# FoX scores of a hybrid trunk layer: forget bias as one contraction of split parts, causal bias in one pass, weight splits and score maxima ahead of the GLA gate chain

### What does this kernel compute?

```python
def fox_mixer(q, k, v, f_logit, f_b):                 # 4 heads of 128, S = 256
    ...
    log_f = jax.nn.log_sigmoid(f_logit + f_b)
    F = jnp.cumsum(log_f, axis=1).transpose(0, 2, 1)  # (B, heads, S)
    for i in range(S // FOX_BLOCK):                   # blocks of 128 queries
        lo, hi = i * FOX_BLOCK, (i + 1) * FOX_BLOCK
        s = jnp.einsum('bhqd,bhkd->bhqk', qh[:, :, lo:hi], kh[:, :, :hi])
        s = s + F[:, :, lo:hi, None] - F[:, :, None, :hi]
        p = jax.nn.softmax(jnp.where(mask, s, -jnp.inf), axis=-1)
        outs.append(jnp.einsum('bhqk,bhkd->bhqd', p, vh[:, :, :hi]))

def gla_mixer(q, k, v, g, a_low, w2, b2, norm_g):
    log_a = jax.nn.log_sigmoid(a_low @ w2 + b2) / 16
    cum = jnp.cumsum(heads(log_a), axis=3)            # within chunks of 64
    q_dec, k_inv, k_end = qh * exp(cum), kh * exp(-cum), kh * exp(last - cum)
    ...
```

### What does the change do?

The bias becomes one contraction over 128 rows. `bias_q` holds F rounded to fp32r (rows 0 to 3), the remainder (rows 32 to 35) and ones (rows 64 to 67 and 96 to 99). `bias_k` holds ones in each head's own row for the first two groups, and minus the two parts of F for the last two; GpSimd lays down what is constant. The causal bias is multiplied with fp32r copies. The three tiles lie in storage that is free at that time. On VectorE, `split_lo(15)`, the maxima and the normalization of the probabilities move ahead of most of the GLA gate chain, and `split_lo(16)` into it; on ScalarE `split_hi(15)` and the exponentials of the scores move likewise. TensorE's order is as it was.

```diff
--- before.py
+++ after.py
@@ -157,6 +157,13 @@
         x_lo = [same_place("x_lo_first", "mixT", 0, [P, KD, T]), same_place("x_lo_then", "hT", 0, [P, KD, T])]
         w_split = same_place("w_split", "wbuf", 0, [P, 3, 2, HALF])
 
+        ident_r = same_place("ident_r", "mixT", 11 * T, [P, P])
+        causal_r = same_place("causal_r", "mixT", 11 * T + P, [P, P])
+
+
+        bias_k = same_place("bias_k", "mixT", 0, [P, FH, T])
+        bias_q = same_place("bias_q", "mixT", 10 * T, [P, T])
+
         zneg = k_inv
         zln = gk
 
@@ -221,6 +228,8 @@
         f_abs = sem("f_abs")
         f_ln = sem("f_ln")
         F_made = sem("F_made")
+        F_hi_made = sem("F_hi_made")
+        bias_begun = sem("bias_begun")
         z_done = sem("z_done")
         z_abs = sem("z_abs")
         z_ln = sem("z_ln")
@@ -491,6 +500,17 @@
             nc.gpsimd.memset(chunk_causal[0:CHUNK, CHUNK:P], 0.0)
             nc.gpsimd.tensor_copy(count[:, :], count_i).then_inc(consts_made, 1)
 
+            pool.wait_ge(x_lo_moved, 1)
+            nc.gpsimd.memset(bias_k[:, :, :].bitcast(F32), 0.0)
+            nc.gpsimd.tensor_copy(ident_r[:, :], ident[:, :])
+            nc.gpsimd.tensor_copy(causal_r[:, :], causal_bias[:, :])
+            step(nc.gpsimd.memset(bias_q[:, :].bitcast(F32), 0.0))
+            for r in (0, 32):
+                step(nc.gpsimd.tensor_copy(bias_k[r:r + FH, :, :],
+                                           ident[r:r + FH, r:r + FH].unsqueeze(2).to_broadcast([FH, FH, T])))
+            step(nc.gpsimd.memset(bias_q[64:64 + FH, :].bitcast(F32), 1.0))
+            nc.gpsimd.memset(bias_q[96:96 + FH, :].bitcast(F32), 1.0).then_inc(bias_begun, 1)
+
             pool.wait_ge(w_free[0], FRONT_USES[0])
             nc.gpsimd.memset(glog, -3e38)
             nc.gpsimd.memset(selwT[NARROW], 0.0)
@@ -591,14 +611,10 @@
             link(nc.scalar.activation(zneg, zneg, ACT.Exp))
             nc.scalar.activation(zneg, zneg, ACT.Ln, bias=1.0).then_inc(z_ln, 1)
 
+            split_hi(15)
             act.wait_ge(cum_made, 1)
             nc.scalar.activation(k_inv, cum, ACT.Exp, scale=1.0 / GATE_NORM).then_inc(grown, 1)
             nc.scalar.activation(decay[:, :], last[:, :], ACT.Exp, scale=1.0 / GATE_NORM)
-            act.wait_ge(used, 1)
-            nc.scalar.activation(k_inv, cum, ACT.Exp, scale=-1.0 / GATE_NORM).then_inc(grown, 1)
-            act.wait_ge(used, 2)
-            nc.scalar.activation(cum, cum, ACT.Exp, scale=1.0 / GATE_NORM).then_inc(grown, 1)
-            split_hi(15)
             for t in range(TT):
                 read_proj(fox_v[:, t, :])
 
@@ -609,7 +625,11 @@
                     nc.scalar.activation(probs[:, h, lo:lo + n], bank[4 + h][:, lo:lo + n], ACT.Exp,
                                          bias=nmax[:, TT * h + t:TT * h + t + 1],
                                          accum_out=psum_row[:, TT * h + t:TT * h + t + 1]).then_inc(exp_made, 1)
+            act.wait_ge(used, 1)
+            nc.scalar.activation(k_inv, cum, ACT.Exp, scale=-1.0 / GATE_NORM).then_inc(grown, 1)
             split_hi(16)
+            act.wait_ge(used, 2)
+            nc.scalar.activation(cum, cum, ACT.Exp, scale=1.0 / GATE_NORM).then_inc(grown, 1)
             split_hi(17)
             for t in range(TT):
                 read_proj(gla_v[:, t, 0:COLS])
@@ -843,7 +863,21 @@
             dve.wait_ge(consts_made, 2)
             link(V.memset(F_rows[:, 1, :], 1.0))
             link(V.tensor_tensor_scan(F_rows[:, 0, :], F_rows[:, 1, :], ftmp[0:FH, 0:T], 0.0, ALU.mult, ALU.add))
-            V.tensor_scalar(F_rows[:, 1, :], F_rows[:, 0, :], -1.0, None, ALU.mult).then_inc(F_made, 1)
+            dve.wait_ge(bias_begun, 1)
+            V.tensor_copy(bias_q[0:FH, :], F_rows[:, 0, :]).then_inc(F_hi_made, 1)
+            dve.wait_ge(F_hi_made, 1)
+            V.tensor_tensor(bias_q[32:32 + FH, :], F_rows[:, 0, :], bias_q[0:FH, :].bitcast(F32),
+                            ALU.subtract).then_inc(F_hi_made, 1)
+            heads = ident[0:FH, 0:FH].unsqueeze(2).to_broadcast([FH, FH, T])
+            V.scalar_tensor_tensor(bias_k[64:64 + FH, :, :],
+                                   bias_q[0:FH, :].bitcast(F32).unsqueeze(1).to_broadcast([FH, FH, T]), -1.0, heads,
+                                   ALU.mult, ALU.mult)
+            dve.wait_ge(F_hi_made, 2)
+            V.tensor_copy(F_rows[:, 1, :], bias_q[32:32 + FH, :].bitcast(F32)).then_inc(F_hi_made, 1)
+            dve.wait_ge(F_hi_made, 3)
+            V.scalar_tensor_tensor(bias_k[96:96 + FH, :, :],
+                                   F_rows[:, 1, :].unsqueeze(1).to_broadcast([FH, FH, T]), -1.0, heads,
+                                   ALU.mult, ALU.mult).then_inc(F_made, 1)
             dve.wait_ge(proj_read, 6 * CC)
             V.tensor_scalar(fq, fq, float(DH) ** -0.5, None, ALU.mult).then_inc(fq_scaled, 1)
             split_lo(14)
@@ -855,38 +889,36 @@
                                            0.0, ALU.mult, ALU.add)
             link(ins)
             V.tensor_copy(last[:, :], cum.rearrange("p (n c) -> p n c", c=CHUNK)[:, :, CHUNK - 1]).then_inc(cum_made, 1)
-
-
+            split_lo(15)
+
+            for h in range(FH):
+                dve.wait_ge(scores_done, h + 1)
+                for t in range(TT):
+                    lo, n = (0, P) if t == 0 else (P, 2 * P)
+                    V.tensor_reduce(nmax[:, TT * h + t:TT * h + t + 1], bank[4 + h][:, lo:lo + n], AX_X, ALU.max,
+                                    negate=True).then_inc(max_made, 1)
             dve.wait_ge(grown, 1)
             V.scalar_tensor_tensor(gq, gq, float(P) ** -0.5, k_inv, ALU.mult, ALU.mult).then_inc(used, 1)
+            for h in range(FH):
+                dve.wait_ge(exp_made, TT * (h + 1))
+                link(V.reciprocal(rinv[:, TT * h:TT * h + 2], psum_row[:, TT * h:TT * h + 2]))
+                for t in range(TT):
+                    lo, n = (0, P) if t == 0 else (P, 2 * P)
+                    ins = V.tensor_scalar(probs[:, h, lo:lo + n], probs[:, h, lo:lo + n],
+                                          rinv[:, TT * h + t:TT * h + t + 1], None, ALU.mult)
+                ins.then_inc(probs_made, 1)
+
             dve.wait_ge(grown, 2)
             dve.wait_ge(cum_made, 1)
             V.tensor_tensor(k_inv, k_inv, gk, ALU.mult).then_inc(gla_ready, 1)
             V.tensor_tensor(cum.rearrange("p (n c) -> p n c", c=CHUNK),
                             last[:, :].unsqueeze(2).to_broadcast([P, H * NCH, CHUNK]),
                             cum.rearrange("p (n c) -> p n c", c=CHUNK), ALU.subtract).then_inc(used, 1)
+            split_lo(16)
             dve.wait_ge(gla_ready, 1)
             dve.wait_ge(grown, 3)
             V.tensor_tensor(gk, gk, cum, ALU.mult).then_inc(gla_ready, 1)
-            split_lo(15)
-
-            for h in range(FH):
-                dve.wait_ge(scores_done, h + 1)
-                for t in range(TT):
-                    lo, n = (0, P) if t == 0 else (P, 2 * P)
-                    V.tensor_reduce(nmax[:, TT * h + t:TT * h + t + 1], bank[4 + h][:, lo:lo + n], AX_X, ALU.max,
-                                    negate=True).then_inc(max_made, 1)
-            for h in range(FH):
-                dve.wait_ge(exp_made, TT * (h + 1))
-                link(V.reciprocal(rinv[:, TT * h:TT * h + 2], psum_row[:, TT * h:TT * h + 2]))
-                for t in range(TT):
-                    lo, n = (0, P) if t == 0 else (P, 2 * P)
-                    ins = V.tensor_scalar(probs[:, h, lo:lo + n], probs[:, h, lo:lo + n],
-                                          rinv[:, TT * h + t:TT * h + t + 1], None, ALU.mult)
-                ins.then_inc(probs_made, 1)
-
             conv(2)
-            split_lo(16)
             for h in range(FH):
                 dve.wait_ge(probs_turned, h + 1)
                 V.tensor_copy(probsT[:, h, :], bank[4 + h][:, 0:3 * P]).then_inc(probsT_made, 1)
@@ -1332,16 +1364,14 @@
             pe.wait_ge(fq_scaled, 1)
             pe.wait_ge(F_made, 1)
             for h in range(FH):
-                pick = ident[0:FH, h:h + 1]
                 for t in range(TT):
                     lo, n = (0, P) if t == 0 else (P, 2 * P)
                     dst = bank[4 + h][:, lo:lo + n]
                     q = fq[:, h * T + t * P:h * T + (t + 1) * P]
                     mm(dst, q, fk[:, h * T:h * T + n], start=True, stop=False)
-                    mm(dst, F_rows[:, 0, t * P:(t + 1) * P], pick.to_broadcast([FH, n]), start=False, stop=False)
-                    mm(bank[4 + h][:, lo + n - P:lo + n], ident[:, :], causal_bias[:, :], start=False,
+                    mm(bank[4 + h][:, lo + n - P:lo + n], ident_r[:, :], causal_r[:, :], start=False,
                        stop=False, skip_group_check=True)
-                    ins = mm(dst, pick.to_broadcast([FH, P]), F_rows[:, 1, 0:n], start=False, stop=True)
+                    ins = mm(dst, bias_q[:, t * P:(t + 1) * P], bias_k[:, h, 0:n], start=False, stop=True)
```

(13 more changed lines are left out.)

### What did one profiled run look like?

How to read it: one execution, slowest core, us unless ns; L and a number is a source line. 1 busy time by engine, 2 the same in 40 slices (tenths; PEclk the granted TensorE clock), 3 DMA queues, 4 the chain that set the end, 5 groups by cost and what they waited for, 6 DMA issues and landing times.

```text
span 1387.8 us, 21415 instructions
## 1 busy us (share of the span) xinstructions
PE 1177.9 (85%) x8102; PEld 665.1 (48%) x8103; DVE 516.3 (37%) x898; ACT 278.5 (20%) x379; POOL 5.2 (0%) x24
## 2 busy tenths in 40 slices
PE   5599999999999887787779899877778768879886
PEld 5599976886558643333333333333333333333332
DVE  2533456696333422333222232332323322332423
ACT  1433364232422211110001111100111000111112
POOL 1000000000000000000000000000000000000000
PEclk9899996999999999999999999998999998999999
DMA  8454541346325679999999998999999999999993
GB/s 254 118 184 165 183 146 61 124 180 242 121 102 221 253 298 426 429 425 429 424 424 429 424 429 352 402 429 423 428 426 428 425 425 425 428 427 426 427 424 147
DMA packets 81380, 448.71 MB, mean 323 GB/s; under 512 B 18590, under 2 KB 18748, under 8 KB 49996
## 3 DMA queue, kind: packets, MB, share of 16 engines
q1 hardware_dynamic: 65952, 446.71, 78.3%
q10 hardware_dynamic: 15404, 1.66, 0.9%
HBM read 446.25 MB, written 2.10 MB: 323 GB/s over the span
## 4 chain that ended last, share of the span: by engine, by line
PE 58%; DMA 33%; issue 3%; ACT 2%; ACTq 2%; DVE 1%; SPq 1%; DVEq 0%
DMA wbuf<-in_ffn_w_up 32%; PE bank L1531 16%; PE bank L1214 9%; PE bank L1264 8%; PE bank L1563 5%; PE bank L1551 4%; PE bank L1296 4%; PE bank L1316 3%; PE bank L1506 2%; PE bank L1518 1%; ACTq L526 1%; SPq L404 1%; ACT arena L703 1%; PE bank L1457 1%; DMA y<-in_x 1%
## 5 line engine op out<-in xcount | busy, mean ns | idle before, releaser
L1531 PE MATMUL bank<-wbuf,arena 128*32 128x256 f32 (+1 forms) x3520 | 286.4, 447 | 116.7 <-DMA wbuf<-in_ffn_w_up 71.3
L1531 PEld LDWEIGHTS bank<-wbuf,arena 128*32 128x32 f32 (+1 forms) x3520 | 136.8, 125 | 274.1 <-issue 147.4
L1563 PE MATMUL bank<-arena 128*128 128x512 f32 x480 | 213.1, 597 | 26.6 <-ACT arena L719 26.6
L1169 DVE TENSOR_TENSOR y<-bank,y 128x512 f32<-128x512 f32 x240 | 165.9, 691 | 136.4 <-PE bank L1563 136.4
L1123 DVE TENSOR_TENSOR arena<-bank,arena 128x128 f32<-128x128 f32 (+1 forms) x30 | 9.4, 313 | 420.2 <-ACT arena L714 420.2
L1563 PEld LDWEIGHTS bank<-arena 128*128 128x128 f32 x480 | 88.7, 190 | 153.3 <-issue 153.3
L1551 PE MATMUL bank<-wbuf,arena 128*32 128x512 f32 (+1 forms) x960 | 126.9, 596 | 1.7 <-DMA wbuf<-in_ffn_w_down 1.7
L709 ACT ACTIVATE arena<-bank 128x256 f32<-128x256 f32 (+1 forms) x30 | 12.6, 419 | 570.7 <-PE bank L1531 570.7
L798 DVE TENSOR_TENSOR w_split<-wbuf,w_split 128x4096 fp32r<-128x4096 f32 x21 | 92.8, 4421 | 85.5 <-ACT w_split L552 85.4
L1214 PE MATMUL bank<-x_hi,w_split 128*128 128x256 f32 x704 | 93.1, 285 | 15.5 <-ACT w_split L552 13.4
L1214 PEld LDWEIGHTS bank<-x_hi,w_split 128*128 128x128 f32 x704 | 88.5, 193 | 16.4 <-ACT w_split L552 13.8
(11 more groups left out here) (284 smaller groups left out, 822.7 us busy)
## 6 DMA issues: line engine op xcount, KB each, us to landing
wbuf<-in_ffn_w_gate SPq DMA_DIRECT2D x60, 2048.0 KB, 18.2
wbuf<-in_ffn_w_up SPq DMA_DIRECT2D x60, 2048.0 KB, 22.7
wbuf<-in_ffn_w_down SPq DMA_DIRECT2D x60, 2048.0 KB, 22.0
wbuf<-in_w_in SPq DMA_DIRECT2D x22, 2048.0 KB, 7.5
wbuf<-in_w_out SPq DMA_DIRECT2D x8, 2048.0 KB, 8.1
y<-in_x SPq DMA_DIRECT2D x4, 1024.0 KB, 8.7
result<-y SPq DMA_DIRECT2D x4, 512.0 KB, 2.7
arena<-in_final_norm_g ACTq DMA_DIRECT2D x1, 1024.0 KB, 6.9
```

Source lines behind the costliest of these rows:

```text
L1169: V.tensor_tensor(cols, bank[1 + s % 3][:, :], cols, ALU.add).then_inc(y_added, 1)
L1531: ins = mm(bank[4][S * j:S * (j + 1), 0:width], xTe[:, kk * S:(kk + 1) * S], wbuf[:, b, j // (J // 2), a:a + width], start=(kk == 0), stop ...
L1563: mm(bank[1 + s % 3][:, :], selwT[S][:, c // groups, t * P:(t + 1) * P], o_sb[:, c % groups * COLS:(c % groups + 1) * COLS], start=True, s ...
```

### How long did it take before?

| what | value |
|---|---|
| median of three runs | 1388.38 us |
| the profiled execution's own time, and its span | 1389.56 us, 1387.8 us |
| TensorE matmul busy | 1177.9 us (85%) |
| VectorE busy, ScalarE busy | 516.3 us (37%), 278.5 us (20%) |
| chain that ended last | PE 58%, DMA 33%, issue 3%, ACT 2% |
| score matmuls on TensorE, first start to the next `tokens()` | 212.24 to 237.05 us |

### What did the forecast say?

It took TensorE as the bound: the 24.8 us score stage falls to 11 or 12 us, gaining 13 to 14 us, with 1 to 2 us at risk from VectorE. Net 14 us, so 1374 us, range 1370 to 1380.

### What happened to the run time?

Change in run time: -1.6%.

The changed kernel takes 1368.41 us (median of four runs, 1364.35 to 1369.54) against 1390.55 us for the kernel before in the same comparison (1388.05 to 1394.39). The ratio is 0.984, with a 95% interval of 0.9822 to 0.9859, so 20 to 25 us are gained. The forecast was 1374 us, with a range from 1370 to 1380: the right side, but the gain was put too small.

What follows compares the result with a forecast made beforehand.

Steps and rivals of the forecast that it cites:

- the price of what stays: TensorE's score stage: a head's two q by k products last 1.2 us at full clock, 4.7 us for four heads.
- The 16 one-pass matmuls: Score stage, causal and bias matmuls: 0.25 us each, 4 us, against 458 ns for each of two causal records before.
- The full-clock sum of 8.7 us: Score stage if the clock stays up: 4.7 us of products and 4 us of one-pass matmuls, a gain of 18 us.
- The second: the clock: Granted clock falls again late in the score stage, which stretches it to 11 or 12 us; gain 13 to 14 us.
- the 1.9 us behind it: First sixteen matmuls after the score stage: 5.70 us against 3.79 for the same sixteen, an excess expected to stay.
- VectorE's lag: At the last conv taps, done 2.9 us before TensorE needs them: a lagging VectorE costs 1 to 2 us of gain.
- TensorE as the bound: Score stage, 24.8 us: TensorE works without a gap, so what leaves this stage moves the rest of the kernel forward.
- the extra work of VectorE: Split parts of F before the scale of q: about 3.9 us more, done by 210.2, still ahead of 212.24.
- The fear that it would eat the whole gain: Later steps: VectorE, 38 of 40 us busy from 280 to 320, sets the pace; its 3.9 us are paid, 1392 us.
- slack for the gate chain: GLA gate chain, reordered on VectorE and ScalarE: it has over 20 us until the GLA scores need it.

Runs made afterwards that it cites:

- the two runs made from the changed kernel: The changed kernel with causal and bias matmuls put back to float32 pairs, 1368.14 us; and with the old order of work on VectorE and ScalarE, 1374.65 us.

### Why the prediction had the direction right and the size wrong

**The main cause.** TensorE set the pace in the score stage, and the stage was slow because its matmuls alternated between contractions over 128 rows and over 4. With the two bias contractions padded by zero rows to 128, and no pass and no matmul saved, the kernel took 1370.0 us, a ratio of 0.987 (0.983 to 0.991) to the kernel before, and the stage fell from 24.6 to 9.5 us. The whole change has a ratio of 0.984 (0.982 to 0.986) and a stage of 4.4 us. So the full-height contraction brings 15.1 of the stage's 20.2 us; leaving out the fourth matmul 2.6 us more (9.46 to 6.84), and the one-pass type the last 2.4 us (6.84 to 4.43). In the kernel's time these last two can't be told from nothing, as the two intervals overlap.

**What alternation costs.** At full clock a narrow float32 matmul followed the last one after 0.41 us where the row counts alternate and after 0.22 us where they don't; a head took 3.86 against 2.41 us. Four heads at 3.86 us would be 15.4 us, so of the 24.6 about 9 us were the low clock and about 6 us the gaps, by this estimate. With the 4-row matmuls kept but put behind all the 128-row ones, the stage took 12.1 us. The Trainium skill has a rule that fits, in "TensorEngine Tiling (Array Packing)", section "Key Properties": "Changing tiling mode (not just tile) drains the TensorE". The trace shows the gap at each change of row count, 0.2 us, but not which tiling mode the 4-row matmuls ran in. It also shows that weight loads are no longer hidden at such a change: each started together with its own matmul, and 0.11 us ahead of it in the padded run.

The same gap stands where both contractions are over 128 rows and the weights change between 128 and 64 columns. In the kernel before, in the GLA matmuls ahead of the convolution's mean, the next one started after 0.63 us, where 128x256 float32 matmuls of one kind follow after 0.43:

```profile
327.78:337.58 9.80, 9.80 (x43) 4.02 (x41) 6.81 (x18) 2.51 (x12) 0.00 (x0) 1.00 0.83 302
```

```profile
336.37 0.70 PE L1398 MATMUL bank<-arena 128*128 128x256 f32 x2
...
337.00 0.65 PE L1404 MATMUL bank<-arena 128*64 128x256 f32 x4
```

The granted clock is the third figure from the end, 1.00. Those gaps are in the changed kernel too (303.50 to 313.20 us, at a clock of 1.00); what their removal would bring was not tested.

**The step that failed first: the price of what stays.** The prediction took 1.2 us for a head's two q by k products at full clock and kept it, 4.7 us for four heads. Those are the lengths of the two records' pairs in the alternating stage, 0.49 and 0.70 us, which overlap their neighbours; from start to start they were 0.42 and 0.63 us and held the gaps. Without the gaps the two follow after 0.22 and 0.43 us, 0.65 us a head, 2.6 us in all. The 16 one-pass matmuls were put at 0.25 us each, 4 us; what is left of the measured 4.43 us is 1.8 us, 0.11 us each, an estimate, as it takes the 2.6 us from the padded run. The full-clock sum of 8.7 us was thus twice the truth. The sign could be read before the result: the causal matmul over 128 full rows took 0.41 us to the next one, while 128-wide float32 matmuls elsewhere in the same trace stood 16 records in 1.95 us, 0.24 us a pair:

```profile
275.68 1.95 PE L1368 MATMUL bank<-arena 128*128 128x128 f32 x16
```

**The second: the clock.** The prediction expected it to fall again late in the stage, since small matmuls would be no denser, and kept 2 to 3 us there and 1.9 us behind it. It stayed at 1.00, and the sixteen matmuls behind the stage took 3.80 us instead of 5.70. Density alone doesn't tell it: with float32 matmuls over 128 rows, back to back, it stayed at 1.00 for the 9.5 us of the padded stage; with 4-row ones, equally back to back, it fell after some 3 us. In the stage before the change, 4-row matmuls and gaps came together. Gaps alone don't tell it either: in the 9.8 us of alternating 128- and 64-column matmuls above the clock stayed at 1.00. Those two steps make up the missing 8 us: 11 to 12 us were forecast for the stage and 4.4 came, and the 1.9 us behind it were gained as well. The forecast was also 1 to 2 us higher than its own terms, which give 11 to 13 us: it put VectorE's lag at 1 to 2 us and didn't take it off the 13 to 14.

**What was right: TensorE as the bound, and the extra work of VectorE.** The gain of the stage went through to the end: 20.8 us are gained from the first score matmul to the convolution's mean, and the kernel gained about 22. The split parts of F were put at 3.9 us more on VectorE; the trace has 3.5 us in place of 0.28, and the scale of q ended 1.4 us ahead of the first score matmul. VectorE is full from 212 to 300 us, and the loss of 1 to 2 us forecast for its lag came as about 1.2 us, but not where it was forecast, so the size is in part luck. The last conv taps still ended 2.65 us before TensorE needed them (2.9 before). Instead TensorE lost 0.8 us at the transposes of the probabilities, and the new order alone, with the old scores, made the same stretch 1.2 us longer. The fear that it would eat the whole gain (1392 us) did not come true, because VectorE had been idle for 25.5 of the 88 us from 212 to 300 (it is 0.7 us now), and that idle time is what the shorter stage used up.

**What the prediction passed over: the new order is needed to keep the gain.** It spoke of the order only as slack for the gate chain. With the new scores and the old order the ratio is 0.991 (0.988 to 0.994), and TensorE waits 7.7 us in the middle of the next weight half for a bank that ScalarE reads only behind the gate chain. With the new order and the old scores it is 1.0003 (0.998 to 1.003). The slow stage had hidden the chain: the order is worth nothing alone and 8.9 us of TensorE's stretch with the fast scores. With the padded scores, whose stage is 9.5 us and not 4.4, the old order left TensorE no wait from 205 to 330 us.

### What carries over to other kernels?

Where short matmuls over a few rows stand between matmuls over 128 rows, pad the contraction with zero rows or put the short ones together, before thinking about passes; the first costs one larger tile and no time on TensorE, as a float32 matmul took the same 0.22 us (narrow) over 4 rows as over 128. Price the instructions that stay from a place where their neighbours are of their own kind, not from the stage that is to be mended. When a stage on the bounding engine shrinks by 20 us, ask what the other engines did under its cover, and move what the next stage needs (a bank's read, the maxima) ahead of what it doesn't.

### What did the runs show of the hardware that was not expected?

- The granted clock depends on more than gaps. It fell to half some 3 us into a gapless run of float32 matmuls over 4 rows, and stayed at 1.00 in gapless ones over 128 rows for 9.5 us, 124 of them zero in the bias matmuls. It also stayed at 1.00 through 9.8 us of matmuls over 128 rows with a gap at every change between 128 and 64 weight columns.
- The height of the contraction has no effect on the duration of one matmul: at full clock the steps are 0.22 us (128 columns) and 0.44 us (256 columns) with 4 rows and with 128. The Trainium skill says the same of 32 rows, in "TensorE: Matmul & The Clock Gate", section "Why this matters for your kernels": "K=32 single mm = same time as K=128". The run with the 4-row matmuls together agrees.
- While GpSimd laid down the constants of the bias tiles, VectorE slowed. Four operations that took 1.38 us before took 2.91 us, and 2.92 and 2.90 us in the two runs made from the changed kernel. It cost nothing, as TensorE didn't wait for VectorE there; what the two shared was not tested by a run. The row before the change, and those after it:

```profile
195.66 1.38 DVE L822 TENSOR_SCALAR arena<-arena,tapT,vecT 128x256 f32<-128x256 f32 x4
```

```profile
191.45 2.75 POOL L509 CAST bias_k<-ident 4x1024 fp32r<-4x1024 f32 x2
...
192.25 2.91 DVE L842 TENSOR_SCALAR arena<-arena,tapT,vecT 128x256 f32<-128x256 f32 x4
```
